# Values stored with a block of ones beside each head, and the position bias added by VectorE

## What was changed

The value tiles get 192 columns for each head pair, `[V of head 0 | ones | V of head 1]`. One matmul of 128 output rows for each head then gives the weighted values and the sums: head 0 has its values in rows 0 to 63 and its sums in rows 64 to 127 of the output bank, head 1 its sums in rows 0 to 63 and its values in rows 64 to 127 (of the sums bank in the sample, of the second half of the one bank in the prompt). GpSimd writes the ones. The bias is added by VectorE, in place, in the score banks; Exp waits for it. In the sample ScalarE copies the two sums to `rec_s` (a new `sums`) and VectorE takes the reciprocal there, one unit later than before. In the prompt the logarithm becomes two instructions and the final product two. Tiles are moved to make room.

```diff
+        V_sa = sb("V_sa", O_ACT + 32768, (4, 8, 192))
+        V_sb = sb("V_sb", O_WD, (3, 8, 192))
...
# PE, prompt, weigh
-                            pe.matmul(b[po:po + 64, 0:256], lhsT=V_p[:, seq * 2 + kc, hp * 128 + po:hp * 128 + po + 64],
-                                      rhs=pT[:, h, kc * 256:(kc + 1) * 256], start=kc == 0, stop=False, skip_group_check=True)
-                    for kc in range(2):
-                        for h in range(2):
-                            po = h * 64
-                            m = pe.matmul(b[po:po + 64, 256:512], lhsT=ones[:, 0:64],
-                                          rhs=pT[:, h, kc * 256:(kc + 1) * 256], start=False, stop=kc == 1,
+                            m = pe.matmul(b[:, h * 256:(h + 1) * 256], lhsT=V_p[:, seq * 2 + kc, hp, h * 64:h * 64 + 128],
+                                          rhs=pT[:, h, kc * 256:(kc + 1) * 256], start=kc + h == 0, stop=kc == 1,
...
# PE, sample, scores of a local unit
-                        pe.matmul(b[h], lhsT=ident, rhs=bm.tile((hp, h))[:, u - 4], start=True, stop=False, skip_group_check=True)
...
-                                          start=False, stop=True, skip_group_check=True)
+                                          start=True, stop=True)
...
# PE, sample, weigh (cached keys; the local ones alike)
-                            pe.matmul(o[po:po + 64], lhsT=cv.tile(hp)[:, u, po:po + 64], rhs=pT[:, h], start=u == 0, stop=False,
-                                      skip_group_check=True)
-                        for h in range(2):
-                            po = h * 64
-                            m = pe.matmul(d[po:po + 64], lhsT=ones[:, 0:64], rhs=pT[:, h], start=u == 0, stop=False,
+                        for h, b in ((0, o), (1, d)):
+                            m = pe.matmul(b, lhsT=cv.tile(hp)[:, u, h * 64:h * 64 + 128], rhs=pT[:, h], start=u == 0, stop=False,
...
# ACT, prompt
-                    act.activation(out=t, in_=ot.tile(x)[:, 256:512], func=AF.Ln).then_inc(*LNR.up(x))
+                    act.activation(out=t[0:64], in_=ot.tile(x)[64:128, 0:256], func=AF.Ln).then_inc(*LNR.up(x + (0,)))
+                    act.activation(out=t[64:128], in_=ot.tile(x)[0:64, 256:512], func=AF.Ln).then_inc(*LNR.up(x + (1,)))
...
# ACT, sample
+                def sums(hp):
+                    t = rec_s.take(("s", hp))
+                    act.wait_ge(*MM.of(("pv", "s", hp, 6)))
...
+                    act.activation(out=t[0:64], in_=ot.tile(("s", hp))[64:128], func=AF.Copy).then_inc(*LNR.up(("s", hp, 0)))
+                    act.activation(out=t[64:128], in_=st.tile(("s", hp))[0:64], func=AF.Copy).then_inc(*LNR.up(("s", hp, 1)))
...
                 for hp in range(8):
                     for u in range(7):
+                        if hp > 0 and u == 1:
+                            sums(hp - 1)
...
                         for h in range(2):
+                            if u >= 4:
+                                act.wait_ge(*BSUM.of(x + (h,)))
                             act.activation(out=t[:, h], in_=sc.tile(x + (h,)), func=AF.Exp).then_inc(*PT.up(x + (h,)))
...
# DVE, sample
-                        dve.wait_ge(*MM.of(("pv", "s", hp, 6)))
-                    h = slice(256 * half, 256 * half + 256)
-                    dve.reciprocal(out=rec_s.tile(("s", hp))[:, h], in_=st.tile(("s", hp))[:, h]).then_inc(*REC.up(n))
+                        dve.wait_ge(*LNR.of(("s", hp, 1)))
+                    t = rec_s.tile(("s", hp))[:, 256 * half:256 * half + 256]
+                    dve.reciprocal(out=t, in_=t).then_inc(*REC.up(n))
...
-                        if hp > 0 and u in (0, 1):
-                            recip(hp - 1, u)
+                        if hp > 0 and u in (1, 2):
+                            recip(hp - 1, u - 1)
                         if hp > 0 and u == 2:
                             finish(hp - 1)
+                        if u >= 4:
...
+                                dve.tensor_tensor(out=b, in0=b, in1=bm.tile((hp, h))[:, u - 4], op=ALU.add).then_inc(
+                                    *BSUM.up(x + (h,)))
...
# POOL
-                    pool.dma_start(out=cv.tile(hp), in_=cv_in[hp].rearrange("p (a b) -> p a b", a=4)).then_inc(
-                        *sig["cv_%d" % cv.number(hp)].up(hp, 16))
+                    for h in range(2):
+                        pool.dma_start(out=cv.tile(hp)[:, :, h * 128:h * 128 + 64],
+                                       in_=cv_in[hp].rearrange("p (a t n) -> p a t n", a=4, t=2)[:, :, h]).then_inc(
+                            *sig["cv_%d" % cv.number(hp)].up((hp, h), 16))
...
+                    pool.memset(V_p.rearrange("p a b n -> p (a b) n")[:, :, 64:128], 1.0).then_inc(*CST.up("ones_p"))
...
+            pool.wait_ge(*MM.of(("pv", "s", 7, 6)))
             for dc in range(4):
                 load_down("p.1", dc)
```

More of the change, by code:

```diff
@@ L80, in before @@
         return sig.of(key)
-SIGS = ("mm", "sq", "hT", "qT", "kT", "sg", "sgd", "kTs", "msb", "lnv", "rstd", "evA", "evD", "prod", "tn", "xup", "bias", "dvec",
+SIGS = ("mm", "sq", "hT", "qT", "kT", "sg", "sgd", "kTs", "bsum", "msb", "lnv", "rstd", "evA", "evD", "prod", "tn", "xup", "bias", "dvec",
         "ca", "bbf", "fdc", "dcfix", "pT", "lnr", "rec", "oO", "stg", "xn", "xsq", "xln", "xrs", "xab", "xuv", "xu", "xsc",
@@ L145, in emit @@
         XN, XSQ, XLN, XRS, XAB, XUV, XU, XSC = (sig[n] for n in ("xn", "xsq", "xln", "xrs", "xab", "xuv", "xu", "xsc"))
-        CST, SCT, SGD, KTS = sig["cst"], sig["sct"], sig["sgd"], sig["kTs"]
+        CST, SCT, SGD, KTS, BSUM = sig["cst"], sig["sct"], sig["sgd"], sig["kTs"], sig["bsum"]
         L_C, L_G, L_B, L_S, L_F, L_XP, L_XO, L_XH, L_D, L_DX, L_BMC, OUT = (
@@ L207, in emit @@
         qT_p = sb("qT_p", O_ACT, (8, 1024))
-        V_p = sb("V_p", O_ACT + 16384, (8, 1024))
+        V_p = sb("V_p", O_ACT + 16384, (8, 8, 192))
         kT_p = [sb("kT_p0", O_A + 8192, (8, 512)), sb("kT_p1", O_B + 8192, (8, 512))]
-        pt_p = ring("pt_p", [sb("pT_p%d" % i, O_ACT + 32768 + 2048 * i, (2, 512)) for i in range(2)])
-        stg = ring("stg", [sb("stg%d" % i, (O_ACT + 36864 + 2048 * i) if i < 4 else O_SG + 2048, (512,), F32) for i in range(5)])
+        pt_p = ring("pt_p", [sb("pT_p%d" % i, O_ACT + 40960 + 2048 * i, (2, 512)) for i in range(2)])
+        stg = ring("stg", [sb("stg%d" % i, O_WD + 2048 * i, (512,), F32) for i in range(5)])
         rec_p = ring("rec_p", [sb("rec_p%d" % i, O_SG + 1024 * i, (256,), F32) for i in range(2)])
@@ L219, in emit @@
         ck = ring("ck", [sb("ck0", O_SA + 6144, (512,)), sb("ck1", O_SA + 7168, (512,))])
-        cv = ring("cv", [sb("cv0", O_SB + 3072, (4, 128)), sb("cv1", O_XSH + 8192, (4, 128))])
+        cv = ring("cv", [sb("cv0", O_SB + 3072, (4, 192)), sb("cv1", O_WD + 9216, (4, 192))])
         pt_s = ring("pt_s", [sb("pT_s%d" % i, O_A + 8192 + 2048 * i, (2, 512)) for i in range(4)] +
@@ L307, in down_ring, with v_s, v_columns, of_heads @@
             return (wdx, "wdx") if stg_ == "s.1" and 2 <= dc < 6 else (wd, "wd")
+        def v_s(tc):
+            return V_sa[:, tc] if tc < 4 else V_sb[:, tc - 4]
+        def v_columns(v):
+            return v.rearrange("p a (t n) -> p a t n", t=3)[:, :, 0:3:2]
+        def of_heads(b):
+            return b.rearrange("p (a t n) -> p a t n", a=2, t=2)
         def nothing(n):
@@ L642, in weigh @@
                     pt_p.ended(x, MM, ("pv",) + x)
+                pe.wait_ge(*CST.of("ones_p"))
                 prior = None
@@ L658, in attend_s @@
             def attend_s():
-                pe.wait_ge(*CST.of("ident"))
+                pe.wait_ge(*CST.of("ones_c"))
                 pe.wait_ge(*L_BMC.of("bmc"))
@@ L698, in scores @@
                             m = pe.matmul(b[h][:, c0:c0 + n], lhsT=kT_s[kt][po:po + 64, hp, ko:ko + 128], rhs=q,
-                                          start=False, stop=True, skip_group_check=True)
+                                          start=True, stop=True)
                     m.then_inc(*MM.up(("sc",) + x))
-                    if u == 6:
-                        for h in range(2):
-                            bm.ended((hp, h), MM, ("sc",) + x)
                 def weigh(hp, u):
@@ L710, in weigh @@
                         d = open_in(st, ("s", hp))
-                        pe.wait_ge(*landed(cv, "cv", hp))
+                        pe.wait_ge(*sig["cv_%d" % cv.number(hp)].of((hp, 1)))
                         if hp == 0:
@@ L731, in weigh @@
                             n = 128 if q0 < 0 else q1 - q0
[L732 to L741, removed]
+                            for h, b in ((0, o), (1, d)):
+                                m = pe.matmul(halo_cols(b) if q0 < 0 else b[:, q0:q1], lhsT=v_s(tc)[:, hp, h * 64:h * 64 + 128],
+                                              rhs=pT[:, h, c0:c0 + n], start=False, stop=False, skip_group_check=True)
                     if u == 6:
-                        for h in range(2):
```

(77 more changed lines are left out.)

5 lines of the change are left out of this document (1 added, 4 removed).

## The computation

```python
# prompt: 32 sequences of 256 tokens, dense
p = softmax(q @ k.T * scale);  o = p @ v
# sample: 2-D window with a learned bias, and 512 cached keys
s_loc = einsum('brqhd,brikhd->bhrqik', qg, kb) * scale + bias     # NEG_INF outside the window
s_ctx = einsum('brqhd,bnhd->bhrqn', qg, ck) * scale
p = softmax(concatenate([s_loc, s_ctx], axis=-1))
o = p_loc @ v_window + p_ctx @ cached_v
```

## Baseline

| | before |
|---|---|
| time, median of 3 runs | 1421.07 us (1416.57 to 1426.9) |
| the profiled execution's own time | 1418.33 us |
| its span, slowest core | 1416.8 us (cores 1398.5 to 1416.8) |
| TensorE matmul busy | 1260.5 us, 89% |
| TensorE weight load busy | 615.6 us, 43% |
| VectorE busy | 512.6 us, 36% |
| ScalarE busy | 576.3 us, 41% |
| GpSimd busy | 128.8 us, 9% |
| granted TensorE clock, slowest core | 0.953 of full |
| prompt's projections with its attention, 730 to 860 us | TensorE busy 118.18 of 130 us, ScalarE 84.12, VectorE 56.88 |
| sample's attention, 945 to 1121 us, stretch 1050 to 1100 | TensorE busy 49.20 of 50 us, ScalarE 23.36, VectorE 19.09 |

### Profiler output for the unedited kernel

One profiled execution on the slowest core, in us unless ns is written; L12 is line 12 of the kernel. 1 busy time (PEld: TensorE's weight loads), 2 busy tenths in 40 slices (PEclk: granted clock), 3 DMA queues, 4 the chain that ended last, 5 costly groups with the idle time before them and its releaser, 6 DMA issues.

```text
span 1416.8 us, 21970 instructions; the slowest of 8 cores (1398.5 to 1416.8 us)
## 1 busy us (share of the span) xinstructions
PE 1260.5 (89%) x7322; PEld 615.6 (43%) x7450; DVE 512.6 (36%) x962; ACT 576.3 (41%) x1078; POOL 128.8 (9%) x249
## 2 busy tenths in 40 slices
PE   0685997999999989999988998989899999999795
PEld 0432334444444445555544454554334444444342
DVE  0657384452220056220084341453333432117103
ACT  3357245661112256112267654664344314333121
POOL 1100110001110101110000000111111000101100
PEclk9898568999999999999999999999999999999998
DMA  9839874357894635873644553565456244848961
GB/s 201 188 86 257 146 119 124 54 88 132 147 159 84 123 60 87 143 131 62 121 105 105 111 116 63 100 101 81 88 91 118 47 79 84 143 80 143 222 126 59
DMA packets 49115, 162.05 MB, mean 114 GB/s; under 512 B 5969, under 2 KB 12145, under 8 KB 48626
## 3 DMA queue, kind: packets, MB, share of 16 engines
q0 software_dynamic: 34752, 124.17, 51.8%
q1 hardware_dynamic: 14258, 36.48, 7.9%
HBM read 270.11 MB, written 14.68 MB: 201 GB/s over the span
## 4 chain that ended last, share of the span: by engine, by line
PE 75%; DMA 9%; issue 5%; DVE 5%; ACT 5%; POOL 0%; SPq 0%; DVEq 0%; ACTq 0%; POOLq 0%
PE ps L422 31%; PE ps L461 17%; PE ps L583 5%; PE ps L487 5%; DMA w<-guW 4%; PE ps L600 3%; PE ps L524 3%; DMA stage<-xtok_p 2%; DVE tn L1242 1%; PE ps L555 1%; PE ps L369 1%; PE ps L380 1%; DMA stage<-xtok_s 1%; DMA wd<-dW 1%; PE ps L390 1%
## 5 line engine op out<-in xcount | busy, mean ns | idle before, releaser
L422 PE MATMUL ps<-hT_p,w 128*128 128x512 bf16 x1367 | 315.6, 380 | 10.3 <-DMA w<-guW 6.1
L422 PEld LDWEIGHTS ps<-hT_p,w 128*128 128x128 bf16 x1408 | 132.0, 98 | 168.8 <-issue 21.0
L422 PE MATMUL ps<-hT_s,w 128*128 128x512 bf16 (+1 forms) x863 | 166.7, 347 | 12.2 <-DMA w<-guW 7.9
L913 ACT ACTIVATE sq<-ps 128x512 bf16<-128x512 f32 x112 | 63.9, 570 | 250.1 <-PE ps L461 200.6
L461 PE MATMUL ps<-act_p,wd 128*128 128x512 bf16 x688 | 155.5, 379 | 0.9
L934 ACT ACTIVATE sg<-ps 128x512 f32<-128x512 f32 (+1 forms) x110 | 61.4, 559 | 224.0 <-PE ps L422 223.8
L422 PEld LDWEIGHTS ps<-hT_s,w 128*128 128x128 bf16 x880 | 86.7, 99 | 87.1 <-issue 17.7
L461 PEld LDWEIGHTS ps<-act_p,wd 128*128 128x128 bf16 x704 | 68.5, 98 | 82.2
L1304 DVE TENSOR_TENSOR act_s<-sg,ps 128x512 bf16<-128x512 f32 (+1 forms) x66 | 40.0, 608 | 133.8 <-PE ps L422 130.1
L461 PE MATMUL ps<-act_s,wd 128*128 128x512 bf16 (+1 forms) x432 | 82.1, 346 | 4.3 <-DMA wd<-dW 3.8
L1119 ACT ACTIVATE pT_s<-ps 128x512 bf16<-128x512 f32 x112 | 60.7, 595 | 53.4 <-PE ps L698 30.6
(11 more groups left out here) (162 smaller groups left out, 1646.3 us busy)
## 6 DMA issues: line engine op xcount, KB each, us to landing
w<-guW POOLq DMA_DIRECT2D x77, 512.0 KB, 6.5
w<-adaW POOLq DMA_DIRECT2D x48, 512.0 KB, 8.1
wd<-dW POOLq DMA_DIRECT2D x28, 704.0 KB, 7.8
stage<-xtok_s SPq DMA_DIRECT2D x16, 512.0 KB, 7.2
w<-qkW POOLq DMA_DIRECT2D x16, 512.0 KB, 5.8
bm<-BM POOLq DMA_DIRECT2D x16, 384.0 KB, 6.1
wx<-guW POOLq DMA_DIRECT2D x11, 512.0 KB, 12.4
stage<-xtok_p SPq DMA_DIRECT2D x8, 512.0 KB, 13.8
```

What stands on the lines that cost most here:

```text
L422: m = pe.matmul(b[:, 0:w], lhsT=wt[:, half, dc], rhs=hT_t[g, blk][:, dc], start=dc == 0, stop=dc == 7)
L913: act.activation(out=t, in_=psum.tile(n)[:, 0:w], func=AF.Square).then_inc(*SQ.up(x))
```

## Timing with the edit

The kernel now needs 1.9% more time.

The changed kernel takes 1449.24 us (median, 1448.15 to 1526.23), beside 1421.44 us for the kernel before on the same chip: a ratio of 1.0192, 95% interval 1.0145 to 1.0238. It is slower by 27.8 us. Some executions ran with the clock granted lower on part of the cores; the ratios leave them out, and the fifth experiment, run where that was frequent, is read by its stages alone.

What follows compares the result with a forecast made beforehand. The prediction took TensorE to bound the sample's attention and the projections with the prompt's attention. Its terms, -10.3 - 2 + 12 + 6 + 5, came to about +10 us, giving 1431 us, range 1414 to 1446.

Steps and rivals of the forecast that it cites:

- Merging values and ones: Both attentions: hardly any TensorE time removed; four half matmuls cost what two full ones will, 0.43 us.
- The held bank in the prompt: Prompt's one output bank: held longer by a 0.38 us logarithm and a 0.42 us product, adding 5 us.
- six to eight of 32 units: Prompt's attention: the units in which the longer hold of the output bank would show, 5 us together.
- The strongest way that the prediction gave to the other side: Both stages: VectorE and ScalarE keep up, no bank is waited for, only the 12 us gain stays: 1409 us.
- The sample's late division: Sample's attention: divided output comes after TensorE wants the banks, about 1.8 us of stall, seven times, 12 us.
- -10.3 us of matmuls: Sample's attention: the bias products leave TensorE, two of 0.43 us together in each of 24 local units.
- -2 us of issue gaps: TensorE: fewer short instructions may save about 2 us of gaps between issues.
- +6 us of waits: Sample's attention: VectorE's bias adds stand between scores and Exp, about 0.3 us a unit, 24 times.

Runs made afterwards that it cites:

- the fifth experiment: The changed kernel with the sample's weighing put back (64-row products with V and with ones, no copies of the sums by ScalarE): 1444.01 us in the profiled execution.

## Afterwards

### Why the prediction was right in its direction and wrong in its size

The prediction said 1431 us, with a range of 1414 to 1446, and gave a slowdown of over 1% a chance of 0.40 and a time within 1% one of 0.47. The kernel took 1449.2 us, 27.8 more than before.

The main cause is the one PSUM bank that takes the prompt's output. The prompt's attention is 32 units, one head pair of one sequence each: TensorE weighs a unit (its Exp values times values and ones) into the bank, ScalarE takes the logarithm of the sums, VectorE writes the final product, and TensorE has the bank back for the next unit. It now gets it back 0.8 us later in each unit, because the logarithm and the final product became two instructions each. With only those two instructions cut in the kernel before, the prompt's two stages took 19.4 us more; with the prompt's weighing alone put back in the changed kernel, the kernel took 1428.1 us, 1.0044 of before, where the whole change has 1.0192. Another 6.5 us were lost in the sample.

- **Merging values and ones frees hardly any TensorE time: right.** The prediction took two half-wide matmuls for the two heads as running side by side. TensorE is busy 112.7 us in the projections with the prompt's attention before and 112.9 after, where the clock was lower; in the run with a second output bank, at a clock of 0.98 (0.99 before, 0.96 after), it was 111.3. In the sample's stage the half-wide matmuls put back took 141.5 us, the full ones 140.5. So the merging frees about 1 us in each stage. The Trainium skill, "TensorE: Matmul & The Clock Gate", section "Why this matters for your kernels", says that matmuls with few output rows run at the same time when their outputs lie in different column groups; this case agrees, with two of 64 rows and 512 columns in 0.22 us.
- **The held bank in the prompt, 5 us: the step that failed.** The prediction said that a logarithm of 0.38 and a product of 0.42 us more show "in perhaps six to eight of 32 units". The length added was right: from the end of a weighing to the end of its product it was 2.53 us on average before and 3.32 after, from the starts and ends of each over all cores. The count was wrong. The projections with the prompt's attention grew by 16.9 us (126.8 before) and the stage behind them, in which it ends, by 3.1: 20 in all. The prediction names no row for its six to eight. TensorE's idle time ahead of the weighings would suggest such a number (6.2 us, nine times, on core 4 before), but it names only the units that were late already. What decides is the slack, the time by which a hand-over exceeds the shortest one. The weighing never began sooner than 0.57 us after the product of the unit before it had ended, and in the kernel before 19 of 31 hand-overs were within 0.1 us of that least time (core 4), many with no idle time at all, since TensorE was just then done with other work. The other 12 had about 5.5 us of slack together. So 31 x 0.79 us less 5.5 is 19 us, close to the 20 measured. The clock is not the main cause: on core 1 the stage was granted 0.99 of full, as before, and took 142.1 us.
- **The bank, not busy engines: shown.** With every other unit of the second half writing to another bank and the same instructions on every engine, the two prompt stages were 11.3 us shorter, and the kernel took 1439.7 us. The strongest way that the prediction gave to the other side was 1409 us, if ScalarE and VectorE kept up, "since both are under half busy". That premise held in the sample alone: in the prompt's projections of the kernel before, ScalarE was busy 84.12 of 130 us. It also doesn't decide. In the changed kernel ScalarE was busy 96.3 of 143.7 us in that stage, yet TensorE waited for two logarithms, an Exp and two products to end one after the other, not for busy engines.
- **The sample's late division, 12 us of stall: right, a little large for the wait it names.** The prediction had the divided banks ready 7.2 to 9.7 us after the last weighing of a pair; in the changed kernel it was 7.4 to 10.2 us on core 4, and TensorE waited for them 9.2 to 9.6 us in all on the eight cores. With the sample's weighing put back, its stage and the one behind were 13.0 us shorter than in the changed kernel (10.4 and 2.6). Part of the rest are three waits of 1.0 us for an Exp that stood behind ScalarE's two copies of 0.59 us, which the prediction had not counted.
- **The bias moved to VectorE, -10.3 us of matmuls, -2 us of issue gaps and +6 us of waits: the sum right, with some luck.** With the sample's weighing as before, adds of 0.69 us by VectorE and no bias matmuls gave 6.5 us, and putting the matmuls back in the changed kernel cost 6.1 us in the same two stages; the three terms make 6.3. The matmuls were 9.1 us and the waits 3 to 4 us, not 6; no run singles out the issue gaps.
- **The sum.** The prediction's terms make +5 us in the prompt and about +6 in the sample; measured are +20.0 and +6.5 (13.0 less 6.5). The stages grew by 29.6 us together, by medians over the cores; the 3 us left are small differences in the three other long stretches, whose cause stays open.

### What to carry to other kernels

Where one buffer passes between engines in turn, price a change by how long the buffer is held, and count the turns that have no slack, by the time from release to the next use. A turn with no idle time can have no slack either. Cutting an instruction over the partitions to suit a neater matmul layout is paid twice on ScalarE and VectorE (here 0.38 and 0.42 us more), and if both lie between a bank's writing and its release, TensorE waits for it. Where a bank is free, giving it to every other turn removes the wait without touching the instructions: done in half of the prompt's units, it gave back 11.3 us.

### What the runs showed of the hardware

- In the prompt, from the end of VectorE's product to the start of TensorE's next matmul into the same bank, no hand-over was shorter than 0.57 us, before and after, 62 hand-overs on core 4. In the sample of the changed kernel, the first weighing began no sooner than 0.46 us after the last product from the two banks.
- A product from PSUM on 64 partitions and 256 columns took 422 ns, on 128 partitions 424 ns; a logarithm 381 ns, beside 384.
- The granted clock in the projections with the prompt's attention was 0.99 before and 0.96 after (medians; 0.94 on cores 4 and 5). On core 5 TensorE was at the lower level, 1.2 GHz, after idle times of 1.9 and 3.0 us: eight matmuls of 512 columns took 3.45 and 3.62 us, not 1.89. On core 1 the same idle times were followed by no fall (0.99 over the stage), so they alone don't decide it. The lower clock is the small part of the stage's growth: 142.1 us at 0.99 on core 1, 146.5 us at 0.94 on core 4, beside 126.8 us before. The section "HAM oscillation — how this bites in real kernels" of the Trainium skill's page "TensorE: Matmul & The Clock Gate" tells of the clock falling when TensorE waits between bursts; this case agrees that it falls so on core 5, while core 1 kept its clock after the same waits.
